# Hybrid decoder block on eight cores: down weights loaded in pieces, the residual's transposes moved, the final norm regrouped

## The edit

1. `fd2`, `fd3` and `fd4` are loaded in two pieces of two feature tiles, `fd5` in two of one tile; each piece has its own signal, and TensorE waits for a piece and multiplies it before the next (c = 0, then c = 1, inside each piece).
2. The 16 matmuls that transpose the residual move from the product with `w_out` to behind the second piece of `fd2`, and write bank 7 instead of 3; the addition of `otok` moves behind the FFN's activations on VectorE.
3. The final norm's weights are multiplied into the sum on VectorE before the root is there; then VectorE scales columns 0:256 and ScalarE columns 256:512.
4. The second half of the output is stored from ScalarE's queue, the first from SyncE's.

Some signals are merged (`rms2_mm` and `fin_mm` into `rms_mm`, and so on), which moves no work.

```diff
+DOWN = ([("fd0", 0, 4), ("fd1", 0, 4)] + [(f"fd{i}", j, 2) for i in (2, 3, 4) for j in (0, 2)]
+        + [("fd5", j, 1) for j in (0, 1)])
+LAST_LOADS = ("fd2", "fd3", "fd4", "fd5")
...
+            def own_pieces(name):
+                n = LOAD[name]
+                freed(n)
+                for j, width in ((j, width) for name_, j, width in DOWN if name_ == name):
+                    cut = slice(j * D, (j + width) * D)
+                    signal = piece_in[pieces.index((name, j))][0] if j else ring_in[SLOT[n]]
+                    sp.dma_start(ring_at(name)[:, cut], io["w_own"][n][:, cut]).then_inc(signal, 16)
...
-            for name in LOADS[EARLY:]:
+            for name in LOADS[EARLY:-4]:
                 own(name)
-            for c in range(2):
-                sp.wait_ge(s["out_ok"], c + 1)
-                sp.dma_start(io["out"][:, c * PART:(c + 1) * PART], outtok[:, c * PART:(c + 1) * PART]).then_inc(s["out_st"], 16)
-            sp.wait_ge(s["out_st"], 32)
+            for name in LAST_LOADS:
+                own_pieces(name)
+            sp.wait_ge(s["out_ok"], 1)
+            sp.dma_start(io["out"][:, 0:PART], outtok[:, 0:PART]).then_inc(s["out_st"], 16)
+            sp.wait_ge(s["out_st2"], 16)
+            sp.wait_ge(s["out_st"], 16)
...
-            act.wait_ge(s["fin_mm"], 1)
-            root(frms[:, :], pb[:, 4, 0:1], s["fin_rms"])
+            act.wait_ge(s["rms_mm"], 2)
+            root(frms[:, :], pb[:, 4, 0:1], s["root_ok"])
+            act.wait_ge(s["gained3"], 2)
+            act.wait_ge(s["recip_ok"], 2)
+            act.activation(outtok[:, PART:BANK], gfinal[:, PART:BANK], ACT.Copy, scale=frstd[:, :]).then_inc(s["out_ok2"], 1)
+            act.wait_ge(s["out_ok2"], 1)
+            act.dma_start(io["out"][:, PART:BANK], outtok[:, PART:BANK]).then_inc(s["out_st2"], 16)
...
-            pe.wait_ge(s["mT_ok"], 2)
-            for k in range(KT):
-                g, j = divmod(k, 4)
-                mm = pe.matmul(pb[g * OWN:(g + 1) * OWN, 3, j * P:(j + 1) * P], hown[:, k, :], ident[:, :],
-                               start=True, stop=True)
-            mm.then_inc(s["htok_mm"], 1)
...
-            for i in range(6):
-                name = f"fd{i}"
-                pe.wait_ge(*loaded(name))
-                ks = range(4 * i, min(4 * i + 4, FT))
+            last = len(DOWN) - 1
+            for i, (name, j, n) in enumerate(DOWN):
+                pe.wait_ge(*landed(name, j))
+                k0 = 4 * int(name[2])
                 for c in range(2):
-                    for k in ks:
+                    for k in range(k0 + j, k0 + j + n):
...
                         for g in range(2):
-                            o = (k - 4 * i) * D + g * BANK + c * PART
+                            o = (k - k0) * D + g * BANK + c * PART
                             mm = pe.matmul(pb[g * OWN:(g + 1) * OWN, 2 + c, 0:PART], actT[:, order[k], :],
-                                           ring_at(name)[:, o:o + PART], start=k == 0, stop=k == FT - 1)
-                    if i == 5 and c == 0:
+                                           ring_at(name)[:, o:o + PART], start=k == 0, stop=i == last)
+                    if i == last and c == 0:
                         mm.then_inc(s["fd_mm"], 1)
...
+                if i == 3:
+                    for k in range(KT):
+                        g, jj = divmod(k, 4)
+                        mm = pe.matmul(pb[g * OWN:(g + 1) * OWN, 7, jj * P:(jj + 1) * P], hown[:, k, :], ident[:, :],
+                                       start=True, stop=True)
+                    mm.then_inc(s["htok_mm"], 1)
...
             dve.wait_ge(s["gfinal_in"], 16)
-            dve.wait_ge(s["fin_rms"], 1)
-            dve.reciprocal(frstd[:, :], frms[:, :]).then_inc(s["fin_rstd"], 1)
-            dve.wait_ge(s["fin_rstd"], 1)
             for c in range(2):
                 cols = slice(c * PART, (c + 1) * PART)
-                dve.scalar_tensor_tensor(out=outtok[:, cols], in0=h3tok[:, cols], scalar=frstd[:, :], in1=gfinal[:, cols],
-                                         op0=ALU.mult, op1=ALU.mult).then_inc(s["out_ok"], 1)
+                dve.wait_ge(s["h3_ok"], c + 1)
+                dve.tensor_tensor(gfinal[:, cols], h3tok[:, cols], gfinal[:, cols], ALU.mult).then_inc(s["gained3"], 1)
+            dve.wait_ge(s["gained3"], 2)
+            dve.wait_ge(s["root_ok"], 2)
+            dve.reciprocal(frstd[:, :], frms[:, :]).then_inc(s["recip_ok"], 1)
+            dve.wait_ge(s["recip_ok"], 2)
+            dve.tensor_scalar(outtok[:, 0:PART], gfinal[:, 0:PART], frstd[:, :], None, ALU.mult).then_inc(s["out_ok"], 1)
```

More of the change, by code:

```diff
@@ L333, in build @@
             pt_mm pt_ok zt_mm zt_ok gn_sq gn_rms gn_rstd ya_ok yat_mm yaT_ok yb_ev ybt_mm ybT_ok ub_mm wo_mm m_mul
-            m_ok mt_mm mT_ok o_ev ot_mm h2_ok h2_sq x2_ok rms2_mm rms2_ok rstd2_ok f_sig f_t f_act ft_mm ft_ok
-            ring_used fd_mm htok_mm h2tok_ok gfinal_in h3_ok h3_sq fin_mm fin_rms fin_rstd out_ok out_st ko_ok""".split()
+            m_ok mt_mm mT_ok o_ev ot_mm h2_ok h2_sq x2_ok gained3 rms_mm root_ok recip_ok f_sig f_t f_act ft_mm ft_ok
+            ring_used fd_mm htok_mm h2tok_ok gfinal_in h3_ok h3_sq out_ok out_ok2 out_st out_st2 ko_ok""".split()
         s = {n: sem(n) for n in names}
@@ L355, in loaded, with landed @@
             return ring_in[SLOT[n]], 16 * sum(PIECES if i < EARLY else 1 for i in range(n + 1) if SLOT[i] == SLOT[n])
+        piece_in = [(raw_in[i], 16 * len(range(i, G_END, RAW))) for i in range(RAW)] + [(h_in[i], 16) for i in range(4)]
+        pieces = [(name, j) for name, j, _ in DOWN if j]
+        def landed(name, j):
+            if j == 0:
+                return loaded(name)
+            signal, n = piece_in[pieces.index((name, j))]
+            return signal, n + 16
         block = ctx.enter_context(nc.Block())
@@ L373, in stream, with freed @@
                 sp.dma_start(raw[:, g % RAW, 0:cols], src).then_inc(raw_in[g % RAW], 16)
-            def own(name, cut=slice(None)):
-                n, cols = LOAD[name], load_cols(name)
+            def freed(n):
                 if BEFORE[n] in late_free:
@@ L380, in own @@
                     sp.wait_ge(*ring_free(LOADS[BEFORE[n]]))
+            def own_pieces(name):
[5 more added lines that the diff above has]
+                    sp.dma_start(ring_at(name)[:, cut], io["w_own"][n][:, cut]).then_inc(signal, 16)
+            def own(name, cut=slice(None)):
+                n, cols = LOAD[name], load_cols(name)
+                freed(n)
                 if name == LOADS[RING - 1]:
@@ L711, in _ @@
             act.activation(h2s[:, :, :], h2T[:, :, :], ACT.Square).then_inc(s["h2_sq"], 1)
-            act.wait_ge(s["rms2_mm"], 1)
-            root(rms2[:, :], pb[:, 2, 0:1], s["rms2_ok"])
-            act.wait_ge(s["rstd2_ok"], 1)
+            act.wait_ge(s["rms_mm"], 1)
+            root(rms2[:, :], pb[:, 2, 0:1], s["root_ok"])
+            act.wait_ge(s["recip_ok"], 1)
             def ffn_gate(c):
@@ L1193, in _ @@
                                            start=k == 0, stop=k == KT - 1)
-                    mm.then_inc(s["rms2_mm"], 1)
+                    mm.then_inc(s["rms_mm"], 1)
                 if c >= 1:
@@ L1199, in _ @@
             pe.wait_ge(s["ft_ok"], 2)
-            pe.wait_ge(s["h2tok_ok"], 2)
-            for i in range(6):
-                name = f"fd{i}"
-                pe.wait_ge(*loaded(name))
-                ks = range(4 * i, min(4 * i + 4, FT))
+            last = len(DOWN) - 1
+            for i, (name, j, n) in enumerate(DOWN):
+                pe.wait_ge(*landed(name, j))
+                k0 = 4 * int(name[2])
                 for c in range(2):
-                    for k in ks:
-                        if (c, k) == (0, 2 * (FF_CHUNKS[2][0] // P)):
+                    for k in range(k0 + j, k0 + j + n):
+                        if c == 0 and (name, j) == ("fd4", 0) and k == k0:
                             pe.wait_ge(s["ft_ok"], 3)
                         for g in range(2):
-                            o = (k - 4 * i) * D + g * BANK + c * PART
+                            o = (k - k0) * D + g * BANK + c * PART
                             mm = pe.matmul(pb[g * OWN:(g + 1) * OWN, 2 + c, 0:PART], actT[:, order[k], :],
-                                           ring_at(name)[:, o:o + PART], start=k == 0, stop=k == FT - 1)
-                    if i == 5 and c == 0:
+                                           ring_at(name)[:, o:o + PART], start=k == 0, stop=i == last)
+                    if i == last and c == 0:
                         mm.then_inc(s["fd_mm"], 1)
-                mm.then_inc(s["ring_used"], 1)
+                if j + n == min(4, FT - k0):
+                    mm.then_inc(s["ring_used"], 1)
                 if i == 0:
                     act_T(len(FF_CHUNKS) - 1)
+                if i == 3:
[4 more added lines that the diff above has]
+                    mm.then_inc(s["htok_mm"], 1)
```

(12 more changed lines are left out.)

## The program it belongs to

```python
def rmsnorm(x, g):
    x32 = x.astype(jnp.float32)
    y = x32 * lax.rsqrt(jnp.mean(x32 * x32, axis=-1, keepdims=True) + EPS)
    return (y * g.astype(jnp.float32)).astype(x.dtype)

def swiglu(x, w_gate, w_up, w_down):
    return (jax.nn.silu(x @ w_gate) * (x @ w_up)) @ w_down

# D_MODEL = 1024, D_FF = 2816, 16 meta tokens + 512 tokens, float32
    h = h + 0.5 * swiglu(rmsnorm(h, norm_ffn1[l]), ffn1_w_gate[l], ffn1_w_up[l], ffn1_w_down[l])
    ...                                   # GLA branch, sparse-attention branch, gates
    h = h + merged @ w_out[l]
    h = h + 0.5 * swiglu(rmsnorm(h, norm_ffn2[l]), ffn2_w_gate[l], ffn2_w_up[l], ffn2_w_down[l])
h = rmsnorm(h, norm_final)
return h[:, N_META:]
```

## The kernel as it stood

| | |
|---|---|
| time, median of 3 | 692.13 us (690.41 to 693.24) |
| profiled execution, its own time | 692.86 us |
| its span on the slowest core (core 3) | 691.1 us |
| spans of the 8 cores | 685.7 to 691.1 us |
| TensorE, VectorE, ScalarE busy | 98%, 39%, 30% |
| mean granted TensorE clock | 0.996 on core 3 |
| DMA queue of the loads (q1) | 122.29 MB, 55.8% of 16 engines |

### Its profile

How to read it: one execution, slowest core, us unless ns; L and a number is a source line. 1 busy time by engine, 2 the same in 40 slices (tenths; PEclk the granted TensorE clock), 3 DMA queues, 4 the chain that set the end, 5 groups by cost and what they waited for, 6 DMA issues and landing times.

```text
span 691.1 us, 11515 instructions; the slowest of 8 cores (685.7 to 691.1 us)
## 1 busy us (share of the span) xinstructions
PE 679.7 (98%) x5091; PEld 583.0 (84%) x5091; DVE 272.8 (39%) x348; ACT 210.3 (30%) x328; POOL 189.0 (27%) x132
## 2 busy tenths in 40 slices
PE   9999999999999999999999999999999999999986
PEld 9999999999999999999999998745676877863344
DVE  3553543354235423543364686195454000020101
ACT  4632322322222222222222562217644321111110
POOL 0144523632454245424542452010080000000000
PEclk9999999999999999999999999999999999999998
DMA  8356736733652134213422342559985889599994
GB/s 236 101 138 156 232 91 165 246 93 108 177 175 62 46 109 129 77 54 101 129 77 52 86 136 77 217 168 314 329 292 184 297 286 328 212 313 320 329 341 158
DMA packets 24505, 123.44 MB, mean 179 GB/s; under 512 B 2864, under 2 KB 5680, under 8 KB 19976
## 3 DMA queue, kind: packets, MB, share of 16 engines
q1 hardware_dynamic: 24008, 122.29, 55.8%
q10 hardware_dynamic: 448, 0.43, 0.3%
HBM read 122.42 MB, written 0.28 MB: 178 GB/s over the span
## 4 chain that ended last, share of the span: by engine, by line
PE 89%; DMA 8%; POOL 1%; ACT 1%; DVE 0%; issue 0%; SPq 0%; DVEq 0%; ACTq 0%
PE pb L759 57%; PE pb L796 8%; PE pb L1038 6%; DMA late_bias<-in_w_own 5%; PE pb L1019 4%; DMA raw<-in_w_up 3%; PE pb L1127 2%; PE pb L1211 2%; PE pb L940 1%; PE pb L1090 1%; PE pb L1069 1%; PE pb L1168 1%; POOL wl L424 1%; PE pb L788 1%; PE pb L967 1%; ACT wh L477 1%
## 5 line engine op out<-in xcount | busy, mean ns | idle before, releaser
L424 POOL TENSOR_TENSOR wl<-raw,wh 128x1024 fp32r<-128x1024 f32 (+2 forms) x94 | 170.8, 1821 | 260.8 <-ACT wh L477 231.0
L759 PE MATMUL pb<-xh,wh 128*128 128x264 f32 x784 | 161.0, 286 | 1.8 <-POOL wl L424 1.6
L759 PE MATMUL pb<-xl,wh 128*128 128x264 f32 x784 | 159.9, 285 | 0.0
L759 PE MATMUL pb<-xh,wl 128*128 128x264 f32 x784 | 159.8, 285 | 0.0
L477 ACT ACTIVATE wh<-raw 128x1024 fp32r<-128x1024 f32 (+2 forms) x97 | 80.6, 831 | 258.7 <-PE pb L759 235.5
L759 PEld LDWEIGHTS pb<-xh,wh 128*128 128x128 f32 x784 | 122.0, 188 | 4.0 <-DVE hT L1300 1.6
L759 PEld LDWEIGHTS pb<-xl,wh 128*128 128x128 f32 x784 | 121.6, 188 | 0.0
L759 PEld LDWEIGHTS pb<-xh,wl 128*128 128x128 f32 x784 | 121.5, 189 | 0.0
L759 PE MATMUL pb<-ah,wh 128*128 128x264 f32 x352 | 71.8, 285 | 0.0
L759 PE MATMUL pb<-ah,wl 128*128 128x264 f32 x352 | 71.6, 285 | 0.0
L759 PE MATMUL pb<-al,wh 128*128 128x264 f32 x352 | 71.6, 285 | 0.0
(11 more groups left out here) (271 smaller groups left out, 616.0 us busy)
## 6 DMA issues: line engine op xcount, KB each, us to landing
ring<-in_w_own SPq DMA_DIRECT2D x19, 2048.0 KB, 12.8
raw<-in_w_up SPq DMA_DIRECT2D x44, 512.0 KB, 4.9
ring<-in_w_own SPq DMA_DIRECT2D x20, 512.0 KB, 5.5
raw<-in_w_down SPq DMA_DIRECT2D x32, 256.0 KB, 2.7
late_gla<-in_w_own SPq DMA_DIRECT2D x3, 2048.0 KB, 8.5
late_bias<-in_w_own SPq DMA_DIRECT2D x3, 2048.0 KB, 12.0
ring<-in_w_own SPq DMA_DIRECT2D x3, 1536.0 KB, 21.2
late_rows<-in_w_own SPq DMA_DIRECT2D x2, 2048.0 KB, 13.3
```

Of the source, the lines that this page charges most:

```text
L424: pool.tensor_tensor(wl[:, g % SPLIT, 0:cols], raw[:, g % RAW, 0:cols], f(wh[:, g % SPLIT, 0:cols]), ALU.subtract).then_inc(s["w_lo"], 1)
L759: mm = pe.matmul(pb[:, b + i, 0:HALF], w, x[:, k, i * HALF:(i + 1) * HALF], start=k == 0 and n == 0, stop=k == kts - 1 and n == 2)
```

## Measured

Change in run time: -0.29%.

| | before | after |
|---|---|---|
| time, median of 9 runs each on the same chip | 692.4 us | 689.91 us |
| ratio, the one execution of 750.03 us before left out | | 0.9971 (95% interval 0.9957 to 0.9985) |
| profiled execution, its own time | 692.86 us | 689.61 us |
| its span, slowest core | 691.1 us (core 3) | 687.6 us (core 5) |

The ratio is 2.0 us, with an interval of 1.0 to 3.0 us. The chip of the experiments ran cores 6 and 7, often others, at a mean clock of about 0.957 in nearly every execution, so there I compare pairs of neighbouring cores (0-1, 2-3, 4-5, 6-7) whose clocks were both over 0.99: the longer span of each such pair, averaged.

What follows compares the result with a forecast made beforehand. The prediction took the arrival of the second down product's weights as the bound where the change acts. It summed 692.1 - 1.8 - 0.4 + 0.3 = 690.2 us, said 690.3 us, range 688.3 to 692.6.

Steps and rivals of the forecast that it cites:

- the products behind the last arrival shrink by 1.8 us: Second down product: behind 680.47 us only half of fd4 and fd5 remain, so TensorE ends 1.8 us sooner.
- The reading of the slowest core before: Last 4096-column load lands just before 680.47 us, after a gap; its products then take 3.67 us at full clock.
- fd4 arrives when it did: Weight loads of the second down product: bytes and order stay, so the arrival stays at 680.47 us.
- fd5 never holds TensorE up: End of the second down product: DMA share is only 0.23 from 679.50 us, so fd5 lands soon after fd4.
- moving the transposes gains nothing at the old place and costs nothing at the new one: Transposed residual, 1.53 us of TensorE, moves from 618 us, where loads set the pace later, into slack before fd3.
- The tail: After the last products: about 0.3 us given back by the sum, about 0.4 us gained by scaling and storing side by side.
- the two halves of the sum end within 0.25 us of each other: Tail: a half's pass, 0.44 us, no longer hides behind the other's products, which gives back about 0.3 us.
- scaling and storing side by side gains 0.4 us: Tail: two last passes of 0.44 us and two issues of 0.41 us run side by side, gaining about 0.4 us.
- The way to a slower end: Last products: short waits keep the clock at half, costing 3.2 us more, time 693.5 us; slower by over 0.5%: chance 0.06.

## Afterwards

### Why the prediction was right, and where some of its terms were not

**The cause.** The change made the kernel 2.0 us faster (ratio 0.9971, interval 0.9957 to 0.9985). The gain is the early use of half loads. Behind the arrival of the last data that TensorE waits for, half of fd4 and fd5 are left instead of all of fd4 and fd5: 3.68 us of products instead of 5.40, which is 1.7 us. The experiments were compared by pairs of neighbouring cores at full clock, the longer span of each pair. With the loads in pieces as the only edit, these spans fell by 2.0 us (standard error 0.2). With everything else of the change and whole loads they did not fall (689.86 beside 689.72 us over both series), nor clearly when the pieces were loaded but awaited together (689.88 beside 690.18 us in the same series, standard error 0.35).

**That the products behind the last arrival shrink by 1.8 us was right in its mechanism, and 0.1 us too much.** The forecast's own rows, 1.84 and 1.90 us behind 680.47 us, give an end at 684.2 instead of 685.9 us, which is 1.7 us, as measured. The loads set the pace there: the DMA engines are 0.97 busy up to 676 us, and on the slowest core TensorE waits 0.6 to 0.8 us for each of the last three pieces, the second of fd3 and both of fd4. The Trainium skill, "Perfetto Trace Analysis", section "DMA Optimizations", says that smaller DMAs may let some of them start sooner, and that where the DMA engines are generally idle this may end the whole task sooner. In this trace the engines were not idle (0.97), and the split still gave 1.7 us, since what it shortens is the work behind the last byte.

**The reading of the slowest core before was half right.** The forecast had fd4 land just before 680.47 us, after a gap. It did land then, at about 680.4 us, but the gap of 2.50 us stood before fd3: TensorE worked without a wait from 675.12 us on, and fd3 at a halved clock ended 0.1 us after fd4 had landed. The rows alone could not tell which of the two held TensorE. With the idle time before the waits filled by products that nobody reads, fd3 took 3.67 us instead of 5.36, TensorE waited for fd4, and 5.4 us of products still stood behind it: the arrival held.

**That fd4 arrives when it did held for the time, though the two profiled executions differ.** From SyncE's issue near 610 us to the last byte of fd4 there were 69.0 to 69.7 us on the five slow cores before (0, 1, 3, 5 and 7) and 67.7 to 68.8 us on the same cores after, about 1 us less. That is part of why the two spans differ by more than the times do. But on cores at full clock in the experiments the stretch scattered from 67.2 to 69.3 us with whole loads too, whatever else was changed, and with pieces loaded but awaited together the time did not clearly fall. A sooner arrival, if there is one, is not the gain. That fd5 never holds TensorE up was right for these five cores; on the three others TensorE waited 0.2 to 0.5 us for pieces of fd5, which did not reach the time.

**That moving the transposes gains nothing at the old place and costs nothing at the new one was right for the time.** The move brought the issue of fd4 forward by 0.8 us on every core (35.15 to 34.35 us from the issue near 610 us), and the time did not move: whole loads with the transposes moved gave 689.86 us beside 689.72. That the queue of 33 us of transfers behind the issues swallows the 0.8 us is the likely reason, and was not tested apart.

**The tail was right in sum by luck, as two errors nearly cancel: 0.1 us of gain forecast, 0.2 to 0.3 measured.** That the two halves of the sum end within 0.25 us of each other, which gives back 0.3 us, was wrong. The last piece's pass for the first half ends four matmul instructions, about 0.4 us, before TensorE does, and one pass on VectorE takes 0.43 us, so nothing is given back: with the pieces alone and the old tail, 5.2 us lie between TensorE's end and the end of the core, as before. That scaling and storing side by side gains 0.4 us was too much. The reciprocal is followed by 0.63 us to the issue of the last store instead of 0.95, since ScalarE's scaling takes 0.51 us and starts 0.06 us late, and that store lands 1.9 us after its issue instead of 1.8. From TensorE's end there are 5.0 us with the new tail, on the slowest core after as with whole loads, instead of 5.2.

**The way to a slower end did not come true, and its price was too high.** The forecast feared that short waits keep the clock at half and cost 3.2 us. They kept TensorE at its upper clock level, 2.4 GHz, in the last products of the slow cores (0, 1, 3, 5 and 7) of the profiled execution after the change. It can happen: with the pieces alone one core waited 2.09 us for the second half of fd4, its products then took 3.49 us instead of 1.95, and from there to TensorE's end it took 5.36 us instead of 3.68, so the price is 1.7 us. Nor is the kept clock the gain. With idle time before the waits filled by products that nobody reads, the kernel before gained 0.4 us in spans (standard error 0.3) and nothing in median (716.63 beside 715.7 us). A slow fd3 mostly eats time in which TensorE would have waited for fd4. The Trainium skill, "TensorE: Matmul & The Clock Gate", section "What's actually happening", states that the array's clock is gated to 1.2 GHz when TensorE has been idle. The granted clock of 0.50 behind waits of 2.4 and 2.8 us in the kernel before agrees, while another wait of 2.82 us in it left the clock up.

**Open.** With the pieces alone the pairs gained 2.0 us and the overlap accounts for 1.7. The rest may be fewer falls of the clock behind the last wait, worth 1.5 to 1.7 us on a core that has one, or scatter. The mean clocks point to the first: the longer core shows 0.997 or less, as a fall leaves it, in 36 of 59 pairs before and in 1 of 39 with the pieces, and in the pairs without it the gain is 1.6 us (687.68 beside 689.32 us, standard error 0.3). It was not tested apart. A direct timing of the pieces alone did not show the gain (ratio 1.0028, interval 0.9983 to 1.0074): three of its eight times, and none of those of the kernel before, came from cores at a mean clock of about 0.942.

### What to carry to other kernels

Where an accumulation is fed by loads at the memory's pace, the end is the last awaited arrival plus the products of that granule and of what comes behind it; making the last granules smaller cuts the end by the products of what is no longer awaited, even if the DMA engines are saturated. Count what stands behind the last arrival before anything else, and look at the waits of the weight loads too, as a landing can hide behind slow products. Here, work taken off TensorE ahead of 33 us of queued transfers moved the issues by 0.8 us and not the time, and work put between two awaited loads cost nothing where it fitted the wait.

### What the hardware showed that was not expected

- The length of a wait alone did not tell whether the clock would fall. In the kernel before, one core waited 2.64 us for fd4 and then took 3.67 us for it; another waited 2.42 us and took 5.22 us, at a granted clock of 0.50 (third row, a window of that core). That second core had waited 2.82 us for fd3 just before and then took 3.67 us for it:

```profile
676.20 3.67 PE L1211 MATMUL pb<-ring,actT 128*64 128x256 f32 x32 [2.64 <-DMA ring<-in_w_own]
```

```profile
678.09 5.22 PE L1211 MATMUL pb<-ring,actT 128*64 128x256 f32 x32 [2.42 <-DMA ring<-in_w_own]
```

```profile
679.00:680.00 1.00, 1.00 (x8) 0.62 (x6) 0.00 (x0) 0.00 (x0) 0.00 (x0) 0.50 0.10 41
```

- The store issued from ScalarE's queue landed 1.9 us after its issue, those from SyncE's 1.8 us; 128 KB each.
- In these traces two 1,024 KB pieces arrived no later than one 2,048 KB load: fd4 took 33.8 to 34.5 us from its issue on the slow cores before (0, 1, 3, 5, 7) and its second piece 32.9 to 34.1 us on the same cores after.
- The issue of the second piece of fd5 kept SyncE for 6.7 us on core 3 after, where that of the first piece took 0.3 us. Nothing stood behind it but the store of the output, so it cost nothing here; why it is so long stays open.
